# Row statistics of tiles 3 to 7 as ScalarE squares within the tile before, and another timetable for the late weight casts

**Trace summary.** The page is one execution under the profiler, slowest core; times in us unless marked ns, Lnnn a source line. Parts: engine busy times, 40 slices in busy tenths (PEclk is TensorE's granted clock), DMA queues, the critical chain, the costliest instruction groups (busy, mean ns, idle before and its releaser), DMA issues.

```text
span 1382.0 us, 21227 instructions; the slowest of 8 cores (1372.3 to 1382.0 us)
## 1 busy us (share of the span) xinstructions
PE 1333.5 (96%) x6562; PEld 636.0 (46%) x6631; DVE 787.7 (57%) x1305; ACT 566.0 (41%) x907; POOL 414.0 (30%) x340
## 2 busy tenths in 40 slices
PE   4998999999999998999999999999999999999997
PEld 0544444545666543444444444444444444444443
DVE  5168766724655665286277358447538627726734
ACT  0243223327777645235136235325424513613533
POOL 0415444707777232033033023003203303303301
PEclk9899999999999999999999999999999999999999
DMA  9985998666768579476376458367457547646733
GB/s 291 322 286 166 191 178 179 147 160 145 176 134 172 186 184 226 153 238 226 123 237 220 179 177 284 123 213 244 156 168 244 195 139 243 215 166 204 253 126 149
DMA packets 110269, 270.06 MB, mean 195 GB/s; under 512 B 6336, under 2 KB 74320, under 8 KB 92752
## 3 DMA queue, kind: packets, MB, share of 16 engines
q1 hardware_dynamic: 68144, 235.14, 51.3%
q0 software_dynamic: 16640, 16.78, 10.5%
q10 hardware_dynamic: 25376, 16.79, 3.9%
HBM read 249.79 MB, written 50.34 MB: 217 GB/s over the span
## 4 chain that ended last, share of the span: by engine, by line
PE 85%; SPq 6%; DMA 4%; DVE 2%; issue 2%; ACT 0%; POOL 0%; DVEq 0%; ACTq 0%; POOLq 0%
PE ps L359 50%; PE ps L367 8%; PE ps L492 8%; PE ps L534 7%; PE ps L392 7%; PE ps L502 3%; DMA sb_wb<-scr_w 2%; SPq L1428 2%; DMA sb_gfin<-gfin_bc 1%; SPq L1319 1%; SPq L1430 1%; PE ps L381 1%; DMA sb_ys<-scr_y 1%; PE ps L350 1%; DVE sb_S L990 0%
## 5 line engine op out<-in xcount | busy, mean ns | idle before, releaser
L359 PE MATMUL ps<-sb_hT,sb_wb 128*128 128x512 bf16 x2560 | 577.2, 379 | 6.5 <-DMA sb_wb<-scr_w 6.5
L359 PEld LDWEIGHTS ps<-sb_hT,sb_wb 128*128 128x128 bf16 x2560 | 250.3, 98 | 309.3 <-issue 9.1
L1291 POOL TENSOR_TENSOR sb_S<-sb_S,sb_sq 128x512 f32<-128x512 f32 x56 | 81.7, 1458 | 461.6 <-ACT sb_sq L678 458.5
L359 PE MATMUL ps<-sb_hT,sb_glu_all 128*128 128x512 bf16 x896 | 202.0, 383 | 5.6 <-DVE sb_gateb L868 2.8
L1303 POOL TENSOR_TENSOR sb_t32a<-sb_ys,sb_meanB 128x512 f32<-128x512 bf16 x64 | 83.8, 1318 | 187.1 <-DVE sb_meanB L1029 105.5
L359 PEld LDWEIGHTS ps<-sb_hT,sb_glu_all 128*128 128x128 bf16 x896 | 87.4, 99 | 109.2 <-issue 12.2
L1125 DVE TENSOR_TENSOR sb_mbt<-ps,sb_sg 128x512 bf16<-128x512 f32 x64 | 44.3, 692 | 148.5 <-PE ps L367 148.5
L1176 POOL TENSOR_TENSOR sb_small<-sb_small 128x1 f32<-128x1 f32 x92 | 69.7, 759 | 189.0 <-DVE sb_small L805 118.9
L534 PE MATMUL ps<-sb_s,sb_wb 128*128 128x512 bf16 x512 | 120.9, 379 | 0.0
L367 PE MATMUL ps<-sb_ys,sb_wb 128*128 128x512 bf16 x488 | 118.5, 379 | 2.0 <-DMA sb_wb<-scr_w 0.8
L492 PE MATMUL ps<-sb_wb,sb_hT 128*128 128x512 bf16 x491 | 116.7, 379 | 1.1
(11 more groups left out here) (121 smaller groups left out, 1479.4 us busy)
## 6 DMA issues: line engine op xcount, KB each, us to landing
sb_wb<-scr_w SPq DMA_DIRECT2D x128, 1024.0 KB, 7.0
sb_xn<-x SPq DMA_DIRECT2D x32, 512.0 KB, 16.3
sb_xf<-x SPq DMA_DIRECT2D x32, 512.0 KB, 10.7
out<-sb_xf SPq DMA_DIRECT2D x30, 512.0 KB, 3.9
scr_w<-w_in POOLq DMA_DIRECT2D x10, 1024.0 KB, 27.6
sb_ada<-w_ada SPq DMA_DIRECT2D x8, 1024.0 KB, 20.3
scr_a<-sb_aTs ACTq DMA_DIRECT2D x16, 512.0 KB, 12.0
sb_R<-scr_a SPq DMA_DIRECT2D x32, 256.0 KB, 4.5
```

The source lines that it names most:

```text
L359: last = pe.matmul(b[:, :], w[:, kc, (n % 4) * 128:(n % 4) * 128 + 128], h_strip(i, kc), start=(kc == 0), stop=(kc == 7))
L1291: pool.tensor_tensor(out=S2[:, :], in0=S2[:, :], in1=sq[j % 2][:, :], op=ALU.add).then_inc(sem["pool_s2"], 1)
```

**Timings so far.**

- median of 3 runs: 1384.62 us
- profiled execution: its own time / its span (core 2): 1383.58 / 1382.0 us
- spans of the 8 cores: 1372.3 to 1382.0 us
- TensorE busy (matmul): 1333.5 us, 96%
- VectorE / ScalarE / GpSimd busy: 787.7 (57%) / 566.0 (41%) / 414.0 (30%) us
- TensorE idle while it waited, whole span: 18.1 us for `w_ada` at the start; 7.3 us for weight pieces; 4.1 us for `sb_xn`; 2.8 us for `sb_gateb`; 1.9 us for `sb_Cb`
- a late cast, issue to landing: 27.6 us (median of the ten from `w_in`)
- x rows of a tile quarter, issue to landing: 16.3 us (median)

**Task.**

```python
D_MODEL, BATCH, SEQ = 1024, 8, 4096

def rmsnorm(x, g):
    y = x * lax.rsqrt(jnp.mean(x * x, axis=-1, keepdims=True) + EPS)
    return y * g

mod = c @ w_ada + b_ada
shift, scale, gate = jnp.split(mod, 3, axis=-1)
h = rmsnorm(x, g_pre) * (1.0 + scale[:, None, :]) + shift[:, None, :]
p = h @ w_in                     # 8 blocks of 1024 columns
# branch A: val * sigmoid(glu) -> causal depthwise conv, width 31 -> LayerNorm -> silu -> * silu(z) -> @ w_conv_out
# branch B: gelu(u) * (tril(W_s) layernorm(gelu(v)) + b) * silu(z) -> @ w_sgu_out, in chunks of 128 positions
merged = sigmoid(p_gA) * y_a + sigmoid(p_gB) * y_b
x = x + gate[:, None, :] * (merged @ w_o)
return rmsnorm(x, g_final)
```

**Change tried.**

- The statistics of the rows of tiles 3 to 7 are no longer made by VectorE. ScalarE squares each 128x1024 block into a scratch (`xsq`) and sums it on the way (`x_squares`); GpSimd makes mean + eps of the sum and then the power.
- The rows of tile i+1 are prepared in tile i, in its first half: two squares before the first gate of the tile and two between the gates; the four scalings on VectorE before the tile's first product. Before, they were prepared in the second half of tile i-1. GpSimd makes the four powers first, then adds the four shifts.
- The first four Toeplitz blocks are built at tile 7 (before: tile 6), and the casts are one each at tiles 1, 2, 3, 4 and 7 of pass one (before 2, 2, 1, 1), six in pass two (before five), three in pass three as before.

```diff
-P1_CASTS = {1: 2, 2: 2, 3: 1, 4: 1}
-P2_CASTS = (0, 1, 3, 4, 5)
+P1_CASTS = {1: 1, 2: 1, 3: 1, 4: 1, 7: 1}
+P2_CASTS = (0, 1, 2, 3, 4, 5)
...
 def cast_of(k):
-    return k // 2 if k < 4 else k - 2
+    return k // 2 if k < 8 else k - 4
...
+            def x_squares(i, u):
+                b = 4 * (i % 2) + u
+                on.wait_ge("ld_x%d" % b, 16 * (i // 2 + 1))
+                on.wait_ge("dve_wsm", 1)
+                on.wait_ge("pool_rstd", 4 * (i - 1) + u + 1)
+                on.wait_ge("act_x2", 4 * (i - FIRST_ROWS) + u)
+                act.activation(out=xsq[:, :], in_=xn[b][:, :], func=AF.Square,
+                               accum_out=st6[u][:, 0:1]).then_inc(sem["act_x2"], 1)
...
             for i in range(NT):
+                rows = FIRST_ROWS <= i + 1 < NT
+                if rows:
+                    x_squares(i + 1, 0)
+                    x_squares(i + 1, 1)
                 for j in range(4):
                     glu_gate(i, j)
+                    if rows and j < 2:
+                        x_squares(i + 1, j + 2)
...
+                elif i + 1 < NT:
+                    for u in range(4):
+                        h_scaled(i + 1, u)
                 for j in range(4):
                     glu_val(i, j)
...
                 for j in range(4, 8):
                     glu_val(i, j)
-                    if FIRST_ROWS <= i + 2 < NT:
-                        xprep_a(i + 2, j - 4)
-                        if j > 4:
-                            h_scaled(i + 2, j - 5)
-                if FIRST_ROWS <= i + 2 < NT:
-                    h_scaled(i + 2, 3)
...
-                rstd(u, 5)
+                if i < FIRST_ROWS:
+                    rstd(u, 5)
+                else:
+                    n = 4 * (i - FIRST_ROWS) + u + 1
+                    on.wait_ge("act_x2", n)
+                    pool.tensor_scalar(out=tmp1[u][:, :], in0=st6[u][:, 0:1], scalar1=1.0 / D, scalar2=EPS,
+                                       op0=ALU.mult, op1=ALU.add).then_inc(sem["pool_x2"], 1)
+                    on.wait_ge("pool_x2", n)
+                    rstd(u, 0)
...
-                    rstd_of(i, 0)
-                    for u in range(1, 4):
+                    for u in range(4):
                         rstd_of(i, u)
-                        add_shift(i, u - 1)
-                    add_shift(i, 3)
+                    for u in range(4):
+                        add_shift(i, u)
...
-                if i + 1 < FIRST_ROWS:
+                if i + 1 < NT:
                     prepare(i + 1)
-                if FIRST_ROWS <= i + 2 < NT:
-                    prepare(i + 2)
-                if i == 6:
+                if i == 7:
+                    on.wait_ge("act_x2", 4 * (NT - FIRST_ROWS))
...
-                    on.wait_ge("cast%d" % cast_of(k), 32 if k < 4 else 16)
+                    on.wait_ge("cast%d" % cast_of(k), 32 if k < 8 else 16)
```

More of the change, by code:

```diff
@@ L21 @@
 NCOL = 64
-ROW_STATS = 4 * NT * 5 + 1 + 32 * 4 + 4 * (NT - 1) * 5
 SEMS = ("ld_const", "ld_wst", "ld_bgate", "ld_y",
@@ L32 @@
         "dve_ln", "dve_lnmul", "dve_ys", "dve_ms", "dve_mb", "dve_merged", "dve_res", "dve_fin",
-        "st_mod", "ld_mod", "dve_xs", "pool_hrow", "pool_init", "pool_rstd", "pool_nmr", "pool_toep", "pool_s2", "pool_sub")
-RINGS = (("ld_x", 8), ("ld_gw", 16), ("ld_ada", 8), ("ld_gt", 2), ("ld_w", 2), ("cast", 12), ("st_wo", 2), ("ld_wo", 2),
+        "st_mod", "ld_mod", "dve_xs", "pool_hrow", "act_x2", "pool_x2", "pool_init", "pool_rstd", "pool_nmr", "pool_toep", "pool_s2", "pool_sub")
+RINGS = (("ld_x", 8), ("ld_gw", 16), ("ld_ada", 8), ("ld_gt", 2), ("ld_w", 2), ("cast", 10), ("st_wo", 2), ("ld_wo", 2),
          ("st_a", 4), ("ld_taps", 2), ("ld_R", 4), ("st_y", 4), ("ld_wb", 4), ("ld_xf", 4), ("st_xf", 4))
@@ L52, in stream_order @@
     return o + [(NT - 1, "out", 0), (NT - 1, "out", 1)]
-P1_CASTS = {1: 2, 2: 2, 3: 1, 4: 1}
-P2_CASTS = (0, 1, 3, 4, 5)
+P1_CASTS = {1: 1, 2: 1, 3: 1, 4: 1, 7: 1}
+P2_CASTS = (0, 1, 2, 3, 4, 5)
 P3_CASTS = 3
 FIRST_ROWS = 3
+ROW_STATS = 4 * FIRST_ROWS * 5 + 1 + 32 * 4 + 4 * (NT - 1) * 5
 STREAM = stream_order()
@@ L262, in build_nc @@
         a_bc = at("a_bc", Z + 8 * KB, [128, 1024], F32)
+        xsq = at("xsq", Z + 17 * KB, [128, 1024], BF16)
         shift_bc = at("shift_bc", Z + 12 * KB, [128, 1024], F32)
@@ L830, in h_scaled @@
                 on.wait_ge("ld_mod", 32)
-                on.wait_ge("pool_rstd", xrank[u])
+                n_rstd[0] += 1
+                on.wait_ge("pool_rstd", 4 * i + u + 1)
                 dve.scalar_tensor_tensor(out=xn[b][:, :], in0=xn[b][:, :], scalar=rstd1[u][:, 0:1], in1=a_bc[:, :],
```

**Forecast.** The prediction took TensorE, waiting for a late VectorE at tile starts, to bound pass one: 1384.6 us less 4.7 us of waits and 1.5 us of clock gives 1378.4 us, range 1371 to 1387 us.

**Outcome.** New time over old: 0.9968, so close to no change.

The kernel after takes 1377.74 us (median of 22 runs) against 1381.51 us before (22 runs beside them): ratio 0.9968, interval 0.9957 to 0.9978, so 4.4 us (3.0 to 5.9) are won. The forecast was 6.2 us less.

The account below looks back on a forecast made before the run.

Parts of the forecast that it names:

- VectorE late at a tile's start bounds pass one: Tiles 2 to 7: TensorE idles only where VectorE comes late to a bank, busy with scalings for a tile two ahead.
- Both waits are worth 4.7 us, and the clock gives 1.5 us back: Pass one: TensorE's waits of 2.8 and 1.9 us vanish; 1.5 us of about 1.6 us lost to the clock returns.
- The moved casts leave pass three alone, and nothing is entered for them in pass one: Moved casts do not touch the three of pass three; waits for weight pieces near 530 us stay.
- Rows one tile ahead are in time: Pass one: additions end near 17 to 18 us into a tile, transposes start about 21 us, some 3 us to spare.
- bn_stats leaving VectorE frees nothing that TensorE waits for: Taking bn_stats off VectorE frees nothing else TensorE waits for; no time was entered for it.
- The two ways to the other side: Pass one: five tiles' transposes wait 2 us each, about 1393 us; or tile 7's cast delays convolution inputs a few us.

**Why the prediction was near, and where it was wrong.**

**The main cause.** The kernel won 4.4 us of 1381.5 (ratio 0.9968, 0.9957 to 0.9978) because TensorE no longer waits in tiles 2 and 4 for work of VectorE that stood behind the preparation of rows: 1.9 us for the Cb products on all 8 cores, 1.4 to 3.3 us (mean 1.9) for the gate copies, and 0.6 us of clock in the mean. It needs three things at once: VectorE free for those jobs; casts (the 1 MB transfers by which GpSimd turns late weights into bf16) spread so far apart that GpSimd is not held at their issue; and the second load of v's weights issued ahead of the first Toeplitz blocks, apart from the cast of tile 7. Moving just the VectorE jobs forward in the kernel before gave a ratio of 1.0016 (0.9984 to 1.0049), with GpSimd held at a cast for 9.4 to 28.6 us and TensorE waiting 7.6 to 11.8 us behind the longest four holds. The whole change with the old cast timetable gave 1.0038 (1.0016 to 1.0061). The new timetable alone gave 1.0057 (1.0039 to 1.0076), as load and cast then came together. With all three and the statistics left on VectorE, two tiles ahead, the kernel took 1377.3 us (0.9945, 0.9898 to 0.9992) beside 1376.6 us of the change: the move of the statistics to ScalarE, which gives the change its name, is only one way to free VectorE in time.

**VectorE late at a tile's start bounds pass one: right.** Both waits are gone on all cores, and the Cb products start 0.45 us into the tile.

**Both waits are worth 4.7 us, and the clock gives 1.5 us back: mis-sized.** The forecast took the profiled core for all. Its gate wait was 2.8 us; five of the eight cores had 1.4 us, and the mean of both waits is 3.8 us. The clock of 0.92 over 20 us was that core's too: only the three cores that waited 2.0 us or more for the gate copies show a lower clock behind it (0.72 to 0.74 over 6 us, 1.6 to 1.7 us each), 0.6 us in the mean. 3.8 + 0.6 gives the measured 4.4, but the agreement to the tenth is partly luck: the terms are means over the cores of one execution, and the time is that of the slowest core. Where the change and the kernel before ran beside one another once more, the mean span of the eight cores fell by 3.8 us (1375.5 to 1371.7) and that of the slowest by 6.0 us (1381.3 to 1375.3), over the runs that the ratio counts. That the time itself, 1378.4 us, came within 0.7 us of the measured 1377.74 is luck too: the forecast started from 1384.62 us, the median of 3 runs, which is 3.1 us above the median of 22, and that made up for a gain forecast too large.

**The moved casts leave pass three alone, and nothing is entered for them in pass one: the first half right, the second the step that the runs overturned.** The waits for weight pieces stayed, 5.8 and 5.9 us in the mean. But the forecast asked only what the transfers do to other transfers. GpSimd both issues the casts and computes the powers and shifts, and with the old timetable (two casts each at tiles 1 and 2, one each at tiles 3 and 4) it stood 8.8 to 28.6 us at the issue of the fourth cast in both kernels that had VectorE free, until the second had landed. With the change and the old casts four cores waited 5.8 to 14.0 us for rows. In the profiled execution of the kernel before the hold was 13.2 us at most, and much of it fell into idle time of GpSimd: on core 4 it held up the next power by about 4 us (its input was ready at 176.4 us, it began at 180.53 us). The hold is also what made the gate wait of three cores 2.0 to 3.3 us, since with the new timetable and nothing else it is 1.4 us on all 8.

**Rows one tile ahead are in time: right.** Forecast were the shifts at 17 to 18 us of a tile and transposes at 21 us; the trace has 18.2 and 20.7 us. That margin rests on the squares: with bn_stats on VectorE in the same place all cores wait 20.7 us in all and the kernel takes 1412.2 us, ratio 1.0192. The four additions took 10.70 us, where the forecast had 4 x 2.33 = 9.3 us. A scaling took 3.30 us beside an addition of GpSimd and 1.28 us alone. The Trainium skill, page "SBUF — State Buffer", section "SBUF: two separate sides", says that a VectorE operation with two SBUF inputs and a GpSimd operation that reads SBUF hold the shared ports one after the other; the trace agrees.

**bn_stats leaving VectorE frees nothing that TensorE waits for: right.** VectorE works 28.6 us less, and the kernel that keeps bn_stats two tiles ahead is as fast (1377.3 us beside 1376.6 us).

**The two ways to the other side.** The first was that the transposes of five tiles wait for late rows. It did not come in the change and came when the statistics stayed on VectorE, one tile ahead. The second was that the cast at tile 7 delays the first inputs of the convolution. It does delay them, by 4.5 to 9.5 us, when the Toeplitz blocks stand ahead of v's second load; the move of those blocks to tile 7, which the forecast had not weighed, keeps the two transfers 12 us apart.

Open: why GpSimd is held at the cast. That its DMA queue takes only so much at a time would fit, but no run changed that. Shown is that the issue follows the landing of the older of two casts within about 0.5 us, in all 23 cases of a hold.

**What to carry to other kernels.**

Before a wait on the slowest core is summed, read it on all cores: one execution gave 1.4 to 3.3 us for the same wait, and the one core that was read had 2.8 us. Work that another engine waits for at a stage's start belongs ahead of preparation that has a stage to spare; here two moved calls did as much as new statistics on another engine, with the same casts and loads. A queue that issues large transfers and also computes must not be given more of them than land in time: spread them, and look for GpSimd idle in front of a DMA issue.

**What the runs showed of the hardware.**

- GpSimd, with two 1 MB casts in flight, issued the next one within about 0.5 us of the landing of the older of the two (196.35 us against about 196.0, 179.76 against 179.3, 167.82 against 167.3, and so in all 23 cases), and did no other work until then. With the older one landed there was no hold (core 6 of the kernel before). The profile calls this time "issue" on some cores and puts it down to a VectorE operation on others.
- The ten casts from `w_in` took 20.1 us to land (median) with one cast a tile in pass one, and 27.6 us with pairs at tiles 1 and 2; in the kernel with the order of VectorE changed alone, which has the pairs, one took 57.5 us.
- TensorE's granted clock stayed at 1.00 behind gate waits of 1.4 us and behind the waits of 1.9 us for the Cb products, and fell to 0.72 to 0.74 over 6 us behind gate waits of 2.0 to 3.3 us. Behind the wait of 11.8 us on one core it was as follows (stretches of the kernel with the order of VectorE changed alone, core 5; the columns are busy time of PE, PEld, DVE, ACT and POOL, then granted clock, DMA share and GB/s):

```profile
195.00:201.00 6.00, 1.09 (x3) 0.43 (x4) 3.08 (x4) 0.00 (x0) 3.63 (x4) 0.50 0.79 149
201.00:207.00 6.00, 6.00 (x20) 2.29 (x19) 5.41 (x12) 1.58 (x3) 4.48 (x3) 0.68 1.05 133
207.00:213.00 6.00, 6.00 (x30) 2.69 (x28) 5.49 (x5) 0.02 (x1) 4.58 (x3) 1.00 0.51 110
```

  TensorE had work again from 199.91 us. At 0.50 it ran at 1.2 GHz, and in the stretch from 207 us it was at 2.4 GHz again. The slow clock took 1.1 x 0.50 + 6 x 0.32 = 2.5 us of work, on top of the 11.8 us of the wait itself.
